# Two holds taken out of the first loads, and one held broadcast of c, in a decoder layer

**Trace summary.** How to read it: one execution, slowest core, us unless ns; L and a number is a source line. 1 busy time by engine, 2 the same in 40 slices (tenths; PEclk the granted TensorE clock), 3 DMA queues, 4 the chain that set the end, 5 groups by cost and what they waited for, 6 DMA issues and landing times.

```text
span 402.4 us, 8014 instructions; the slowest of 8 cores (396.9 to 402.4 us)
## 1 busy us (share of the span) xinstructions
PE 385.1 (96%) x3346; PEld 347.0 (86%) x3346; DVE 246.4 (61%) x585; ACT 126.1 (31%) x298; POOL 15.2 (4%) x33
## 2 busy tenths in 40 slices
PE   6999998999999999999999999999999999999991
PEld 6667776878979799999999667899999999998991
DVE  1476641899999945811039488248899926608614
ACT  2465571244141411141230267431432330000002
POOL 1000020000000000303000000100000000000000
PEclk9999999999999999999999999999999999999997
DMA  5999989479068049833996375985799999999501
GB/s 153 265 325 319 340 305 363 187 219 379 27 186 339 0 138 337 282 133 103 307 347 260 128 287 231 325 311 211 208 337 317 338 347 329 340 349 337 239 0 56
DMA packets 11972, 100.65 MB, mean 250 GB/s; under 512 B 1616, under 2 KB 1760, under 8 KB 6560
## 3 DMA queue, kind: packets, MB, share of 16 engines
q1 hardware_dynamic: 9936, 89.16, 64.3%
q0 software_dynamic: 2000, 10.99, 8.2%
HBM read 98.76 MB, written 1.38 MB: 249 GB/s over the span
## 4 chain that ended last, share of the span: by engine, by line
PE 80%; DMA 15%; DVE 3%; ACT 1%; issue 0%; SPq 0%; DVEq 0%
PE ps L1451 25%; PE ps L1773 15%; PE ps L1811 9%; DMA late<-in_w_ff 6%; PE ps L1476 5%; PE ps L1526 5%; DMA ring<-in_w_mod 4%; PE ps L1766 4%; DMA ring<-in_w_scale 3%; DMA ring<-in_w_ka 2%; PE ps L1598 2%; PE ps L1383 2%; PE ps L1431 2%; PE ps L1676 2%; PE ps L1687 1%; PE ps L1660 1%
## 5 line engine op out<-in xcount | busy, mean ns | idle before, releaser
L1451 PE MATMUL ps<-w_parts,z_hi 128*128 128x256 f32 (+3 forms) x588 | 108.3, 285 | 0.0
L1451 PEld LDWEIGHTS ps<-w_parts,z_hi 128*128 128x128 f32 (+1 forms) x588 | 89.6, 185 | 5.9 <-issue 2.9
L1451 PE MATMUL ps<-w_parts,z_lo 128*128 128x256 f32 (+3 forms) x294 | 83.2, 283 | 0.0
L1451 PEld LDWEIGHTS ps<-w_parts,z_lo 128*128 128x128 f32 (+1 forms) x294 | 54.6, 186 | 0.3
L1773 PE MATMUL ps<-mid,ring 128*128 128x138 f32 x384 | 46.9, 280 | 0.0
L1773 PEld LDWEIGHTS ps<-mid,ring 128*128 128x128 f32 x384 | 46.0, 189 | 0.0
L1811 PE MATMUL ps<-mid,ring 128*128 128x136 f32 x384 | 45.0, 279 | 0.0
L1811 PEld LDWEIGHTS ps<-mid,ring 128*128 128x128 f32 x384 | 44.7, 190 | 0.0
L1296 DVE CUSTOM_DVE_ANT_0 tmp<-vr_room,xr 128x1024 f32<-128x1024 f32 x16 | 19.5, 1220 | 12.6 <-DMA vr_room<-in_w_mod 12.4
L687 ACT ACTIVATE xr<-ps,stat 128x256 f32<-128x256 f32 (+3 forms) x26 | 13.3, 521 | 40.6 <-PE ps L1451 40.6
L930 DVE CUSTOM_DVE_ANT_1 tmp<-ring,vr_room 128x1024 f32<-128x1024 f32 x16 | 19.6, 1223 | 9.8 <-DMA ring<-in_w_mod 9.4
(11 more groups left out here) (245 smaller groups left out, 553.2 us busy)
## 6 DMA issues: line engine op xcount, KB each, us to landing
ring<-in_w_ff SPq DMA_DIRECT2D x12, 2048.0 KB, 17.7
ring<-in_w_mod SPq DMA_DIRECT2D x9, 2048.0 KB, 12.0
late<-in_w_ff SPq DMA_DIRECT2D x4, 2048.0 KB, 20.5
ring<-in_w_kv SPq DMA_DIRECT2D x5, 1024.0 KB, 9.0
xr<-in_xT SPq DMA_DIRECT2D x8, 516.0 KB, 11.0
ring<-in_w_scale SPq DMA_DIRECT2D x8, 512.0 KB, 10.3
ring<-in_w_out SPq DMA_DIRECT2D x2, 2048.0 KB, 13.2
mid<-in_w_mod SPq DMA_DIRECT2D x2, 2048.0 KB, 15.1
```

The costliest lines, as they stand in the source:

```text
L1451: mm = pe.matmul(out, z[:, k, cols], w, start=(k == 0 and n == 0), stop=(k == K - 1 and n == 2))
```

**Old kernel.**

- three runs, median (lowest, highest): 403.88 us (402.46, 404.33)
- the profiled execution: time; span of the slowest core (all cores): 404.21 us; 402.4 us (396.9 to 402.4)
- TensorE busy over the span: 385.1 us, 96%
- VectorE, ScalarE busy: 246.4 us (61%), 126.1 us (31%)
- DMA of the core, 0 to 10 us; 10 to 22.3; 22.3 to 45.4; 45.4 to 62; 62 to 75: 153; 275; 326; 324; 292 GB/s
- granted TensorE clock in all of these stretches: 1.00
- chain that ended last, by engine: PE 80%, DMA 15%, DVE 3%, ACT 1%

**Reference program.**

```python
def _adaln(c, w, b, n):
    mod = jnp.dot(jax.nn.silu(c), w) + b
    return jnp.split(mod[:, None, :], n, axis=-1)

def _prompt_layer(x, c, w_ada, b_ada, w_in, ret_gain, w_out, w_ff1, w_ff2):
    ...
    sh_a, sc_a, g_a, sh_f, sc_f, g_f = _adaln(c, w_ada, b_ada, 6)
    z = _rms(x) * (1 + sc_a) + sh_a
    qa, ka, va, qr, kr, vr, gr = _project(z, w_in, pos)      # jnp.dot(z, w_in), split
    ...
```

**Modification.** The first two blocks' loads lose their waits, so that SyncE issues all 8 blocks one behind another. The second broadcast copy of c is issued only when modulation block 1 has landed. The GpSimd instructions behind it (a clearing of part of the keys' tile among them) come behind this wait too, as the queue runs in order.

```diff
 GROUPS = 4
-HELD_LOADS = 2
...
             for k in range(1, K):
-                if k <= HELD_LOADS:
-                    sp.wait_ge(sc_in[k - 1], 16)
                 sp.dma_start(scale_w(k), io["w_scale"][k]).then_inc(sc_in[k], 16)
                 sp.dma_start(x[:, k, :], io["xT"][:, k, :]).then_inc(x_in[k], 16)
                 sp.dma_start(ka_raw[:, k, :], io["w_ka"][k]).then_inc(ka_in[k], 16)
...
             pool.wait_ge(c_row_out, 16)
             pool.wait_ge(ss_made, 1)
             for i in range(2):
+                if i:
+                    pool.wait_ge(mod_in[1], 16)
                 pool.dma_start(c_rows[i], io["c_row"][0, i * D:(i + 1) * D].partition_broadcast(P).rearrange(
                     "p (t n) -> p t n", n=SUB)).then_inc(c_row_in, 16)
```

**Estimate beforehand.** The first 75 us were taken as bound first by arriving weights, then by TensorE. Removed waits of 2.0 us less a 1 us later start gave 1.0; plus 1.1 made 2.1 us off 403.88: 402.0 us, range 399.6 to 404.8.

**After the run.** Run time went up by 0.52%.

The changed kernel took 406.21 us in the median of 22 runs, the kernel before 403.97 us in 22 runs beside it: the ratio is 1.0052, with a 95% interval of 1.0036 to 1.0068. The change cost about half a per cent, 2.1 us. The ratio leaves out three runs in a slower state, two after (427.6 and 429.0 us) and one before (446.4 us), which is why the medians of all runs lie 2.2 us apart.

The account below looks back on a forecast made before the run.

Parts of the forecast that it names:

- The load part: Loads of blocks 1 and 2 without stops: 1.0 us net from block 2 on, plus 1.1 us at modulation block 1, 2.1 us.
- the one on the second copy of c: Held second copy of c, awaited by VectorE until 71.96 us: expected about when it came before, so no loss.
- the slack: VectorE's handover to TensorE, copy ending at 79.23 us, needed at 81.86 us: about 2.6 us spare, shrinking but holding.
- The other side: Transfers share evenly: block 0 3 us late, copy 3 us later, TensorE stalled about 1 us: 405.9 us; chance of slower 0.17.
- The term for the later start of block 0: Start of block 0's products: its inputs share the engines with transfers behind them, so it starts 1 us later.
- The term for waits in blocks 0 and 1: TensorE in blocks 0 and 1: 2.0 us of the 12.4 us were waits, which go once both load stops are removed.
- The wait for modulation block 1: Wait of 1.21 us at 62.03 us for the second modulation block: most of it goes, counted as 1.1 us.

**Why the prediction was wrong.**

It forecast a gain of about 2 us, at 402.0 us; the kernel became 2.1 us slower. The load part had the right sign and was too large. The step that failed is the one on the second copy of c: "I expect the copy about when it came before, so the slack shrinks but holds".

- **The main cause is the hold on the second copy of c.** The two copies, 512 KB each, run one behind the other on GpSimd's queue. Held until modulation block 1 had landed, the second left 7.5 us after the first on the slowest core and took 16.95 us, while modulation and value weights were moving beside it; it landed at 75.46 us. VectorE needs both copies for its row sums, and in its program those sums stand ahead of the steps that add the modulation's shift to the keys, for which TensorE waits. So VectorE waited 8.53 us for the copy, where the slowest core before waited 3.12, and TensorE waited 2.76 us for VectorE. After this wait TensorE's granted clock was 0.66 from 83 to 88 us; wait and clock together made the stretch around them 100.5 us in place of 95.9. In the traces of the three kernels with this hold, 12 of 24 cores show TensorE waiting for VectorE there, up to 3.4 us (one core of the changed kernel, five with the old holds in the loads, six with more idle matmuls); in the three without it, including the kernel before, none of 24 does.
- **Its size.** With the loads issued freely and TensorE kept busy ahead of block 0 by idle matmuls (products of ones that nothing uses), putting the hold in or leaving it out was worth 0.82%, 3.3 us (ratios to the kernel before of 1.0034 and 0.9952, timed in one series). With the old holds in the loads, the hold of the copy alone cost 0.35%. The forecast had nothing for it. The free loads alone gave 0.25%, 1.0 us of the 406.83 us that the kernel before took in that series, where 2.1 us had been forecast for them. If that holds beside the changed kernel's own runs too, the hold took some 3.1 us there, as the kernel lost 2.1; this is a difference, not a measurement, since the changed kernel was not timed in the series of the experiments.
- **Not all of it is shown in the wait.** In the one trace of the changed kernel the wait is on one core, and the next core is only 0.6 us shorter. In the kernel with the hold and idle matmuls the stretch around the wait grew by 2.3 us in the mean of eight cores, and on its slowest core TensorE waited another 2.6 us for MLP weights near the end, against at most 1.2 us in the same kernel without the hold. Whether the hold has a part in that second wait is not shown.
- **Why the slack was misjudged.** The prediction held that the copy would be over about when it was before, since the loads run ahead. But its end hangs on its start, and the start was moved from right behind the first copy to the landing of modulation block 1. The copy's own length was not what changed on the slowest core: it took 19.6 us from its issue before, on core 1, and 16.95 us after, on core 0 (where both had taken at most 12.8 us before). On that core VectorE had no slack to give, as it was already waiting for the copy; on the other seven it was not waiting for it, and on core 0 its sums began at 65.87 us before and at 75.60 us after. The slack of 2.6 us that TensorE had on one core was less than the 3.6 us by which VectorE's sums began later than on the slowest core before, and TensorE itself was ready for them 1.6 us sooner, at 80.25 us.
- **The other side was named, and its number came out by luck.** The prediction gave 405.9 us for a block 0 that starts 3 us late and a copy that lands 3 us later and stalls TensorE by 1 us. The copy did land 3.6 us later than on the slowest core before, but it stalled TensorE by 2.76 us there, and block 0 started only 1.0 us later: the two errors nearly cancel, and the closeness to the measured 406.21 us shows nothing.
- **The term for the later start of block 0 was right in size:** forecast 1 us, measured 9.8 us before and 10.8 us after in the mean of eight cores. What the prediction left out is that TensorE stands idle for 1.6 to 2.6 us there, and that on four of eight cores its granted clock then fell to 0.50 to 0.66 in the stretch from 10 to 15 us. On those cores block 0 to modulation block 0 took 44.9 to 46.3 us, and 43.5 to 44.4 us on the others. Idle matmuls in the wait kept the clock, but what that gives in time is inside the measurement's uncertainty: the kernel with free loads went from 0.9975 to 0.9952 of the kernel before, with overlapping intervals.
- **The term for waits in blocks 0 and 1 was read from one core and taken for all.** It forecast 2.0 us of waits to go. Before the change, block 0 to modulation block 0 took 45.6 to 46.6 us on four cores and 43.5 to 43.6 us on the other four, which had no such waits. The four with the waits were also the four longest (401.6 to 402.4 us against 396.9 to 397.9), so on them there was time to gain; but after the change cores 3, 5 and 6, at the lower clock, took 46.1 to 46.3 us for the same stretch. Modulation block 0 came to TensorE at 54.6 us before and at 55.8 us after in the mean of eight cores: in these two executions the free loads brought nothing forward up to there.
- **The wait for modulation block 1 did go,** as forecast: 1.2 and 0.7 us on two cores before, none after. But TensorE was also later there, and began the block's products at 60.2 us before and 61.1 us after in the mean of eight cores, so the 1.1 us forecast for it was not gained. It was no work of the hold: with free loads and the copy not held it was gone from all eight cores in one run and 0.4 to 1.1 us on three cores in the run with the idle matmuls, and with free loads, idle matmuls and the copy held it was 0.9 us on one core.

What stays open: where the quarter of a per cent of the free loads lies, and whether the hold of the copy really costs more with free loads (0.82%) than with held ones (0.35%, with an interval of 0.06 to 0.65%). In the traces this wait of TensorE was 0.4 us in the mean of eight cores with held loads and 1.7 us with free loads and the idle matmuls, but also only 0.3 us in the changed kernel, which has free loads too; that is one execution of each.

**What to carry to other kernels.**

A transfer that an engine is already waiting for must not be put behind another one: look for the waits that name the transfer before holding it back, on every engine whose program has something for the critical engine behind that wait. Slack measured in the old trace does not carry over if the event that starts the transfer is moved; work out the new start plus its length under the same traffic. And read waits that are to be removed on all cores, since here half of the cores had none.

**What the runs showed that was not expected.**

- A broadcast of 512 KB landed anything from 5 to 20 us after its issue. On core 4 after the change the two took 5.0 and 6.1 us, and there the other queue moved only 0.03 MB from 55 to 60 us. On the slowest core, where 4.18 MB moved beside it and SyncE had issued modulation block 2 at 56.89 us, 1.6 us ahead of it, the second took 16.95 us. It took 18.7 us on the slowest core of the run with idle matmuls and the hold, and 19.6 us on the slowest core before the change, without any hold.
- Waits of TensorE of 1.6 to 2.6 us ahead of a long stretch of products were followed by a granted clock of 0.50 on some cores and of 1.00 on others: core 7 kept 1.00 after 2.6 us, core 5 fell to 0.50 after 1.9 us.
- The four cores that had the waits before the change, 1, 2, 5 and 6, are one of each pair of neighbours (0 and 1, 2 and 3, 4 and 5, 6 and 7), and ran 3.7 to 5.5 us longer than their neighbours.
